# Two transformer blocks on one core: tokens and memory handed over by columns too, dense weights laid out unit by unit

## The diff under test

The host hands over x and mem also transposed (`x_columns`, with the gain `norm_mix` in front of each partition's row, and `mem_columns`), and the dense weights as `dense_first` and `dense_second`: one unit after the other, each as 128 partitions of 8 KB in a row. In the kernel:

- No transposes of x and mem. hT and memT are rounded straight from SBUF, one 128x256 chunk an instruction, 8 on ACT and 8 on DVE each. For x these chunks alternate with those of the weights of v.0 and v.1, and the first units are multiplied chunk by chunk.
- Memory's norm is multiplied in behind the product. The scaling of its rows is gone; `wide_m`, two transposes `rm` behind q0 and the row `row_m` are new. Eviction of km0 to km3 goes from ACT (`feature_out`) to DVE (`memory_keys_out`), behind the next unit's `low`; that of memory's values gets a scale.
- SP's order at the start: v.0 in parts, x's columns between them, v.1, u0, x, u1, memory (both halves counted together), q0, memory's columns, then as before. ACT issues the first two chunks of x's columns.
- The experts' piece that lay behind the memory tokens in the ring waits for km3's eviction, since `row_m` lies there.

```diff
+FIRST_UNITS = {
+    "v.0": ("w_in", "half_rows", 1, 0), "v.1": ("w_in", "half_rows", 1, 1), "u0": ("w_in", "columns", 0),
...
+    "om3": ("w_o_mem", "row_pair", 3),
...
-hT00 hT01 hT10 hT11 +v.0 +v.1 -v.0 -v.1 u0@2 rh@6 u1@3 memT00@6 memT01@7 memT10@0 memT11@1 q0@4 sguw@5 k0@2 +O0@6 +O1@7
-+val.0 +val.1 s0a s0b
++v.0@4 +v.1@5 -v.0 -v.1 u0@2 rh@6 u1@3 rm@7 q0@4 sguw@5 k0@2 +O0@6 +O1@7
...
+    x_span = nc.alloc_sbuf_tensor_at("x_columns", [P, KC + 2048], F32, offset=arena_at + 3 * TILE)
+    x_gain, x_raw = x_span[:, 0:KC], x_span[:, KC:KC + 2048].rearrange("p (c t) -> p c t", t=S)
...
-    def columns(w, i):
-        return w.rearrange("(c p) n -> p c n", p=P)[:, :, 256 * i:256 * (i + 1)]
...
+    order1, order2 = list(FIRST_UNITS), list(SECOND_UNITS)
+    dense1, dense2 = a["dense_first"], a["dense_second"]
...
+    mem_raw = ring[:, 2 * PIECE + UNIT:3 * PIECE].rearrange("p (c t) -> p c t", t=S)
+    row_m, wide_m = [ring[:, 2 * PIECE + o:2 * PIECE + o + S] for o in (0, S)]
...
-        c = first[u].shape[1]
-        SP.dma_start(lanes1[n % len(lanes1)].rearrange("p (c n) -> p c n", c=c),
-                     first[u]).then_inc(lane1_sem[n % len(lanes1)], 16)
+        SP.dma_start(lanes1[n % len(lanes1)], dense1[n]).then_inc(lane1_sem[n % len(lanes1)], 16)
+
+    def load_rows_part(u, c, n):
+        o = slice(512 * c, 512 * (c + n))
+        k = order1.index(u)
+        SP.dma_start(lanes1[k][:, o], dense1[k][:, o]).then_inc(*loads.inc(f"hT{c}"))
+
+    def x_columns(engine, c, n):
+        o = slice(KC + c * S if c else 0, KC + (c + n) * S)
+        engine.dma_start(x_span[:, o], a["x_columns"][:, o]).then_inc(*loads.inc(f"hT{c}"))
 
     def load_row(name, src):
...
     def first_sync():
+        load_rows_part("v.0", 0, 1)
+        SP.dma_start(lanes1[0][:, 512:1024], dense1[0][:, 512:1024]).then_inc(lane1_sem[0], 16)
+        x_columns(SP, 2, 2)
+        load_rows_part("v.0", 2, 2)
+        x_columns(SP, 4, 4)
+        load_first("v.1")
+        load_first("u0")
         for h in range(NH):
             SP.dma_start(X[:, h, :], a["x"][0, h * P:(h + 1) * P, :]).then_inc(*loads.inc(f"x{h}"))
-        for u in order1[0:3]:
-            load_first(u)
-        for h in range(NH):
-            SP.dma_start(memX[:, h, :], a["mem"][0, h * P:(h + 1) * P, :]).then_inc(*loads.inc(f"mem{h}"))
-        load_first(order1[3])
+        load_first("u1")
+        for h in range(NH):
+            SP.dma_start(memX[:, h, :], a["mem"][0, h * P:(h + 1) * P, :]).then_inc(*loads.inc("mem"))
+        load_first("q0")
+        SP.dma_start(mem_raw.rearrange("p c t -> p (c t)"), a["mem_columns"]).then_inc(*loads.inc("memT"))
...
-                    SP.wait_ge(*turned.at("memT11"))
+                    SP.wait_ge(*bank1.freed("km3"))
...
-        PE.wait_ge(*consts.at("ident"))
-        turn(bank1, "hT", [(loads.after(f"x{h}", 1),) for h in range(NH)], src=X)
         open_pair("v")
-        for half in range(2):
-            u = f"v.{half}"
-            rows(u, bank1, split1, unit1, early1, parts1, buffer1, hT, [["v.0"], ["v.1"]], 4 * half, 4, half == 1,
-                 [bank1.freed(f"hT{h}{half}") for h in range(NH)],
-                 row_ready=[row_split.at(f"{u}{c}") for c in range(3)] + [split1.at(u)])
+        for k in range(KC):
+            u, c = f"v.{k // HALF}", k % HALF
+            w = [t[:, 512 * c:512 * (c + 1)] for t in parts1[buffer1[0][u]]]
+            PE.wait_ge(*split1.at(f"{u}{c}" if c < 3 else u))
+            for h in range(NH):
+                last = three(banks[bank1.bank[f"v.{h}"]][:, :], [t[:, k, h * P:(h + 1) * P] for t in hT], w, k == 0,
+                             k == KC - 1)
+                if c == HALF - 1:
+                    last.then_inc(*(early1.inc(u) if h == 0 else unit1.inc(u)))
         f("u0", hT)
...
-        turn(bank1, "memT", [(rows_v.at(f"mem{h}"), rows_s.at(f"mem{h}")) for h in range(NH)], src=memX)
         f("q0", hT)
+        bank = open_bank(bank1, "rm")
+        for h in range(NH):
+            PE.wait_ge(*norm_wide.at(f"mem{h}"))
+            last = PE.transpose(bank[:, h * P:(h + 1) * P], wide_m[:, h * P:(h + 1) * P], ident[:, :])
+        last.then_inc(*turned.inc("rm"))
...
+        def rows_high(u, c):
             n = order1.index(u)
-            SC.wait_ge(lane1_sem[n], 16)
-            for c in range(4):
-                o = slice(512 * c, 512 * (c + 1))
-                done = row_high.inc(f"{u}{c}") if c < 3 else high1.inc(u)
-                SC.activation(parts1[buffer1[0][u]][0][:, o], lanes1[n][:, o], ACT.Copy).then_inc(*done)
+            o = slice(512 * c, 512 * (c + 1))
+            done = high1.inc(f"{u}{c}" if c < 3 else u)
+            SC.activation(parts1[buffer1[0][u]][0][:, o], lanes1[n][:, o], ACT.Copy).then_inc(*done)
+
+        def column_highs(tag, high, raw, gain, chunks_):
+            for c in chunks_:
+                SC.activation(high[:, c, :], raw[:, c, :], ACT.Copy, scale=gain[:, c:c + 1]).then_inc(*t_high.inc(f"{tag}{c}"))
...
-        SC.dma_start(gains[:, G_MIX, :], a["norm_mix"]).then_inc(*loads.inc("gain_mix"))
+        x_columns(SC, 0, 2)
         SC.wait_ge(*consts.at("ones"))
         SC.activation(small[:, 120:121], ones[:, 0:1], ACT.Square).then_inc(*own_s.inc())
-        SC.wait_ge(*loads.after("gain_mix", 1))
-        turned_highs(bank1, "hT", 0, hT[0], G_MIX, groups=(0,))
-        turned_highs(bank1, "hT", 1, hT[0], G_MIX, groups=(0,))
-        rows_high("v.0")
-        turned_highs(bank1, "hT", 0, hT[0], G_MIX, groups=(1,))
-        turned_highs(bank1, "hT", 1, hT[0], G_MIX, groups=(1,))
-        rows_high("v.1")
+        for k in range(KC):
+            if k in (0, 2, 4):
+                SC.wait_ge(*loads.after(f"hT{k}", 2 if k < HALF else 1))
+            column_highs("hT", hT[0], x_raw, x_gain, (k,))
+            if k in (1, HALF):
+                SC.wait_ge(lane1_sem[k // HALF], 16)
+            rows_high(f"v.{k // HALF}", k % HALF)
         high("u0")
         for h in range(NH):
             SC.wait_ge(*loads.after(f"x{h}", 1))
             square_sum(X[:, h, :], XN[:, h, :], f"h{h}", stat("h", h))
         for h in range(NH):
-            SC.wait_ge(*loads.after(f"mem{h}", 1))
-            square_sum(memX[:, h, :], arena[4][:, 1024 * h:1024 * (h + 1)], f"mem{h}", stat("mem", h))
+            SC.wait_ge(*loads.after("mem", 2))
+            square_sum(memX[:, h, :], arena[5][:, 1024 * h:1024 * (h + 1)], f"mem{h}", stat("mem", h))
         high("u1")
-        for h in range(NH):
-            scale_half("mem", h, memX, memX)
...
-        turned_highs(bank1, "memT", 1, memT[0], G_MEM)
-        turned_highs(bank1, "memT", 0, memT[0], G_MEM)
+        SC.wait_ge(*loads.after("memT", 1))
+        column_highs("memT", memT[0], mem_raw, gains[:, G_MEM, :], range(KC))
...
+        SC.wait_ge(*turned.at("rm"))
+        evacuate_part(bank1, "rm", row_m)
...
             high(order1[12 + i])
-            feature_out(f"km{i}", flat(kmT[:, 2 * i:2 * i + 2, :]))
...
+        evacuate(bank1, "vm0.0", vm[:, 0, 0:512], stat("mem", 0))
...
-        def features_out(u, dst, scale):
+        def features_out(u, dst, scale, norms="rh", row_=row_h):
 
             DVE.wait_ge(*unit1.at(u))
-            DVE.wait_ge(*bank1.freed("rh"))
+            DVE.wait_ge(*bank1.freed(norms))
             DVE.scalar_tensor_tensor(out=dst, in0=banks[bank1.bank[u]][:, :].rearrange("p (n t) -> p n t", t=S),
-                                     scalar=scale, in1=row_h.rearrange("p (n t) -> p n t", n=1).to_broadcast([P, 2, S]),
+                                     scalar=scale, in1=row_.rearrange("p (n t) -> p n t", n=1).to_broadcast([P, 2, S]),
                                      op0=ALU.mult, op1=ALU.mult).then_inc(*bank1.inc(u))
 
-        def rows_lows(u):
+        def memory_keys_out(i):
+            features_out(f"km{i}", kmT[:, 2 * i:2 * i + 2, :], 1.0, "rm", row_m)
+
+        def column_lows(tag, parts, raw, gain, chunks_):
+            for c in chunks_:
+                DVE.wait_ge(*t_high.at(f"{tag}{c}"))
+                last = DVE.scalar_tensor_tensor(out=parts[1][:, c, :], in0=raw[:, c, :], scalar=gain[:, c:c + 1],
+                                                in1=parts[0][:, c, :].bitcast(F32), op0=ALU.mult, op1=ALU.subtract)
+            return last
+
+        def rows_low(u, c):
             n, p = order1.index(u), parts1[buffer1[0][u]]
-            for c in range(4):
-                o = slice(512 * c, 512 * (c + 1))
-                DVE.wait_ge(*(row_high.at(f"{u}{c}") if c < 3 else high1.at(u)))
-                done = row_split.inc(f"{u}{c}") if c < 3 else split1.inc(u)
-                DVE.tensor_tensor(p[1][:, o], lanes1[n][:, o], p[0][:, o].bitcast(F32), ALU.subtract).then_inc(*done)
+            o = slice(512 * c, 512 * (c + 1))
+            DVE.wait_ge(*high1.at(f"{u}{c}" if c < 3 else u))
+            done = split1.inc(f"{u}{c}" if c < 3 else u)
```

(32 more changed lines are left out.)

140 lines of the change are left out of this document (59 added, 81 removed), and 5 rows, old and new, of the table SECOND_UNITS.

## The program it belongs to

```python
h = rms_norm(x, norm_mix)                      # x * rsqrt(mean(x*x) + eps) * gain
zu, zv, zq, zk, zval = split(h @ w_in)
a_out = chunked_sgu(gelu(zu), gelu(zv), ...)   # layer norm of v, gating of u
o = diff_attention(zq, zk, zval, lam)          # 4 heads, two softmax maps each
x = x + concat(a_out, rms_norm(o)) @ w_out
x = x + memory_attention(rms_norm(x, norm_xq), rms_norm(mem, norm_mem), w_q_mem, w_kv_mem, w_o_mem)
x = x + hierarchical_moe(rms_norm(x, norm_ffn), ...)   # 32 experts, top 2 of one group
# second block: attention (w_qkv, w_o) and a dense feed-forward (w_up, w_down)
```

## Where the time went without the edit

| | us |
|---|---|
| runs of the kernel | 977.51, 970.64, 977.29 |
| median | 977.29 |
| span of the profiled execution | 971.9 |
| TensorE busy in it | 934.8 |
| first transpose of x on TensorE | 4.85 |
| first unit's first matmul | 10.23 |
| q0 starts | 36.98 |
| SP starts the long stream of experts | 217.64 |

### One profiled run, no edit

The page is one execution under the profiler, slowest core; times in us unless marked ns, Lnnn a source line. Parts: engine busy times, 40 slices in busy tenths (PEclk is TensorE's granted clock), DMA queues, the critical chain, the costliest instruction groups (busy, mean ns, idle before and its releaser), DMA issues.

```text
span 971.9 us, 12898 instructions
## 1 busy us (share of the span) xinstructions
PE 934.8 (96%) x5259; PEld 633.1 (65%) x5259; DVE 443.5 (46%) x761; ACT 351.2 (36%) x568; POOL 25.9 (3%) x40
## 2 busy tenths in 40 slices
PE   7999999998999999999999999888999989999997
PEld 6979889885444443444434443333999889998886
DVE  5887665435232322223222322214776656655444
ACT  6745565532221121221212211115554454454332
POOL 1310000000000000000000000000000000000000
PEclk9999999999999999999999999999999999999999
DMA  9955553479999999999999999999944645555501
GB/s 317 359 191 170 172 173 130 173 272 409 401 429 426 426 428 430 424 430 427 428 428 425 428 427 430 426 428 374 355 154 153 196 129 175 174 182 205 176 1 44
DMA packets 72638, 289.81 MB, mean 298 GB/s; under 512 B 5121, under 2 KB 44673, under 8 KB 59650
## 3 DMA queue, kind: packets, MB, share of 16 engines
q1 hardware_dynamic: 72002, 288.79, 76.3%
q10 hardware_dynamic: 576, 0.17, 0.1%
HBM read 287.90 MB, written 1.05 MB: 297 GB/s over the span
## 4 chain that ended last, share of the span: by engine, by line
PE 83%; DMA 9%; DVE 3%; ACT 3%; issue 2%; POOL 0%; DVEq 0%; ACTq 0%
PE bank L1599 19%; PE bank L455 14%; PE bank L456 14%; PE bank L457 14%; PE bank L1621 10%; DMA ring<-in_w_gate_up_second 5%; DMA ring<-in_attn_w_qkv 4%; PE bank L1571 3%; PE bank L1637 3%; ACT w_high L520 1%; DVE w_low L552 1%; PE bank L755 1%; PE bank L793 1%; PE bank L510 1%; PE bank L1610 1%
## 5 line engine op out<-in xcount | busy, mean ns | idle before, releaser
L552 DVE TENSOR_TENSOR w_low<-ring,w_high 128x2048 fp32r<-128x2048 f32 x76 | 174.0, 2289 | 109.6 <-ACT w_high L520 109.5
L1599 PE MATMUL bank<-ring,arena 128*64 128x512 f32 x928 | 207.2, 595 | 7.3 <-DMA ring<-in_w_gate_up_second 6.0
L520 ACT ACTIVATE w_high<-ring 128x2048 fp32r<-128x2048 f32 x76 | 145.4, 1915 | 138.4 <-PE bank L457 136.2
L1599 PEld LDWEIGHTS bank<-ring,arena 128*64 128x64 f32 x928 | 64.8, 137 | 134.9 <-issue 116.9
L455 PE MATMUL bank<-xT_high,w_high 128*128 128x256 f32 x384 | 110.2, 287 | 1.1 <-DVE xT_low L563 1.1
L1736 DVE SCALAR_TENSOR_TENSOR y_low<-bank,arena,y_high 64x512 fp32r<-64x512 f32 x64 | 48.0, 750 | 138.0 <-ACT y_high L1671 137.5
L1621 PE MATMUL bank<-ring,arena 128*64 128x512 f32 x464 | 106.0, 598 | 4.4 <-issue 4.4
L456 PE MATMUL bank<-xT_low,w_high 128*128 128x256 f32 x384 | 109.2, 285 | 0.0
L457 PE MATMUL bank<-xT_high,w_low 128*128 128x256 f32 x384 | 109.2, 284 | 0.0
L1671 ACT ACTIVATE y_high<-bank,arena 64x512 fp32r<-64x512 f32 x64 | 43.7, 683 | 125.8 <-PE bank L1621 125.3
L1658 ACT ACTIVATE arena<-bank 128x256 f32<-128x256 f32 x32 | 12.3, 385 | 192.0 <-PE bank L1599 192.0
(11 more groups left out here) (296 smaller groups left out, 1496.2 us busy)
## 6 DMA issues: line engine op xcount, KB each, us to landing
ring<-in_w_down SPq DMA_DIRECT2D x28, 2048.0 KB, 28.8
ring<-in_w_gate_up_first SPq DMA_DIRECT2D x27, 2048.0 KB, 25.4
ring<-in_w_gate_up_second SPq DMA_DIRECT2D x27, 2048.0 KB, 26.8
ring<-in_w_down SPq DMA_DIRECT2D x18, 1024.0 KB, 5.0
ring<-in_w_up SPq DMA_DIRECT2D x16, 1024.0 KB, 5.3
ring<-in_attn_w_qkv SPq DMA_DIRECT2D x12, 1024.0 KB, 12.9
ring<-in_w_in SPq DMA_DIRECT2D x10, 1024.0 KB, 11.5
ring<-in_w_kv_mem SPq DMA_DIRECT2D x8, 1024.0 KB, 5.7
```

The costliest lines, as they stand in the source:

```text
L520: SC.activation(parts[buffer[0][u]][0][:, :], lanes[n % len(lanes)], ACT.Copy).then_inc(*high.inc(u))
L552: DVE.tensor_tensor(p[1][:, :], lanes[n % len(lanes)], p[0][:, :].bitcast(F32), ALU.subtract).then_inc(*split.inc(u))
L1599: last = PE.matmul(GU[t * SLOTS:(t + 1) * SLOTS, 0:NGU], xs[:, k, :], wgu[:, :, c, t * (DE // JT):(t + 1) * (DE // JT)], start=k == 0, sto ...
```

## Measured

Slower: a run takes 0.6% more time than it did.

The changed kernel took 979.36 us (median of 6 runs, 977.41 to 982.30). With three more runs beside them, the kernel before took 975.39 (median of 6, 970.64 to 977.51). The ratio is 1.006 with a 95% interval of 1.0041 to 1.0079: 4.0 to 7.7 us slower, within the 1% that was called "same". The medians lie 4.0 apart; the ratio stands for 5.9. The time that was forecast, 979.0, is met, but by luck: it stood on a level of 977.29 for the kernel before, and on +1.7 where +5.9 came.

A forecast was written before the change was run, and what follows sets the result against it. TensorE was busy 934.8 of 971.9 us, with transfers limiting the experts' stage. Start -1.3, keys +2.4 and +0.6 gave +1.7, 973.6; with 5.4 carried to the median, 979.0 us, range 970 to 984.

The forecast's parts named there:

- same: Whole kernel: a time within about 1% (9.8 us) of the kernel before, given chance 0.89.
- +1.7: Whole span: forecast sum of -1.3, +2.4 and +0.6 us, 973.6 for 971.9.
- the keys: Memory keys' eviction on DVE: transposes behind scores(5) 2.4 us late, second turn of o 0.6, km1 and km2 0.
- where nothing happens: After the first block: its shifts pass on one for one, and dense weights unit by unit bring nothing.
- the level: Span to median: the 5.4 us between 971.9 and 977.29 was carried over, making 973.6 into 979.0.
- the start: First block up to q0 and its following transposes: first matmul at 6.9 instead of 10.23, net gain 1.3 us.
- Gain 1.5: q0's start: at 35.5 instead of 36.98, from 0.15 earlier rounding of u1 and 1.34 of scaling removed.
- when is memory there?: Loads at the start: 7.35 MB at 410 GB/s put memory there at 21.5 (20.7 to 24.55).
- The chain behind the squares: ACT and DVE ahead of q0: squares end at 23.6, scaling is gone, the rest as before, q0 at 35.5.
- Rival 2: TensorE gaps of 2.8 and 1.9 lower the clock, 1.1 us a fall: 980.1 for one, 981.2 for both; chance 0.27.
- The cover is 0.4: k0's load: last byte at 33.2, ACT can round it only at 33.6, leaving 0.4 us to spare.

The follow-up runs named there:

- e7: Kernel before, with only the eviction of km0 to km3 moved from ACT to DVE, behind the next unit's low part; ratio 1.0048.
- e3: Kernel before with only the dense weights laid unit by unit; ratio 0.9999.
- e5a: Changed kernel with the first two chunks of x's columns issued by SP, first of all, instead of by ACT; single run, 978.67 us.
- e5b: Changed kernel with v.0 in one transfer of 8 KB rows and x's columns in one of 8.03 KB rows; single run, 980.18 us.
- e1: Changed kernel with u1's rounding on ACT and its low part on DVE put ahead of memory's squares and means; ratio 1.0055.
- e2: Changed kernel with DVE's evictions of km0 to km3 put ahead of the low parts they stood behind; ratio 1.0004.
- e6: Changed kernel with idle matmuls filling TensorE's gaps, 20 ahead of u1 and 13 ahead of q0; ratio 1.0093.
- e9: Kernel before with km0 to km3 evicted by DVE behind the low parts, plus 11 idle matmuls in TensorE's gap behind scores(5); ratio 1.0039.
- e4: Changed kernel with ACT's u1 rounding and v evictions ahead of memory's squares, and DVE's key evictions ahead of the low parts; ratio 0.9986.

## Looking back

### Why the prediction was right and wrong

**Right: the keys.** A wait of 2.4 late and one of 0.6 were forecast, 2.44 and 0.67 came, km1 and km2 cost nothing, and e7 shows that this needs nothing else of the change. The chain was the one that was named: low part of km2, then the eviction, then the bank (88.80, 91.01 and 91.84 above).

**Right: where nothing happens.** A microsecond of the first block went to the end as one (5.50 at the stream, 5.80 in the second block). The dense layout is worth nothing (e3).

**Wrong: the level.** The difference of 5.4 between the span and the median shown was carried to the forecast as if it belonged to the execution. In every run on record with both, the time is 1.2 to 1.6 above the span. On the profiled execution the sum gives 973.6 + 1.4 = 975.0, and the changed kernel's own profiled run took 977.83, its median 979.36. So this term was 4.0 too large, and the two that follow were 2.2 and 1.5 too small; 975.0 + 2.2 + 1.5 + 0.3 - 1.3, the last two from the table of starts, is 977.7, close to the profiled run's 977.83.

**Wrong: the start.** The first matmul was forecast at 6.9 and came at 8.34 (at 6.69 in e5a, with one queue). This cost nothing, since u1 waited for ACT. "Gain 1.5" was the step "when is memory there?": 21.5 by 410 GB/s from 2.65 on. ACT's square started at 23.54. By the row from 0 to 23.54, 347 GB/s had moved 8.17 MB by then. At the 426 of the row from 40 to 42 the 0.82 MB over 7.35 are 1.9 us, so those 7.35 MB were through at 21.6, to which the lag of 0.9 comes. So about 1.0 of the 2.0 is the slow start with short pieces (with whole rows, in e5b, ACT found memory there at 22.56 without a wait), and about 1.0 remains: more than what stood ahead in the queue had been moved when memory landed. That transfers behind it ran alongside would explain it; no run was made on that. The chain behind the squares was right (11.9 forecast, 37.68 - 25.64 = 12.0).

The Trainium skill's page "DMA: Bandwidth & Descriptors", Specifications, has full rate from pieces of 512 B on. This trace disagrees: the first pieces here are 2 KB and more, from two queues, and ran at 215 to 258 GB/s, while whole rows of 8 KB took the same place at 361 to 443 (e5b).

**Wrong: the clock as a rival.** Rival 2 was not the other way that it could go but a part of the sum. It had 1.1 for a fall, 980.1 with one and 981.2 with two; in the profile one came in the first block, in q0, of 1.49. It counted two gaps; the forecast's own times have a third, ahead of u1 (25.3 to 27.8). Over all 13 kernels with a profile: with TensorE idle for 1.7 or more ahead of u1 or q0, the clock fell in four of five (the changed kernel, e1, e2, e5a; not e5b); with less or filled, in none of eight. In or behind the wait of 2.83 to 2.84 after scores(5) it fell in three of six (e1, e6, e7), behind waits of 0.39 or less in none of seven. Counted by waits of 1.75 and more in these three places it is seven of twelve. A further place is the gating, at 56 to 66: six of thirteen fell there, also e9, whose start is that of the kernel before. What decides there stays open. Nor is filling alone a proof, since the filling also moves all that follows; e6 and e9 are one profile each. The Trainium skill's page "TensorE: Matmul & The Clock Gate", HAM oscillation, says the same of waits between bursts; the runs agree in kind, with shorter waits than those of its example, and add that single waits of 1.75 to 2.84 us went with it in those seven of twelve cases.

With that the sizes close: +0.7 and 0.2 at the start where -1.3 was forecast, +1.5 for the clock, +3.1 for the keys as forecast, make 5.5 at the long stream. The keys' part, worth 3.1 in the profile, was 4.7 by e7's times; at the same clock it is 3.1, and the rest is the clock, which falls at this wait in e7's profile.

**Wrong, and hidden: k0.** "The cover is 0.4" had k0's last byte at 33.2. In e4 ACT waited for it until 35.09, since SP issued k0 only at 28.71, behind memory's columns, the sgu weights and the small vectors. In the changed kernel q0 was so late that this did not show.

### What to carry to other kernels

An eviction that moves to an in-order engine has to be priced by what stands ahead of it there (2.2 us of `w_low` here), and put ahead of the work that can wait; a swap in two places gave back most of the loss, 3.3 us of it at the same clock. A wait of 1.75 to 2.84 us on TensorE cost itself here and, in seven of twelve cases, another 1.1 to 2.3 us of slow clock, so that such a gap is dearer than its length. And work taken off the front is only worth what the next engine's order lets through: the gain of the start came out only when the squares, the keys, the loads and the low parts had all been put behind what TensorE waits for.
